# Macaron decoder layer on one core: an add moved from VectorE to GpSimd, output-projection groups of 2, 3, 3 row tiles, and a new order of copies and weight splits ahead of attention

## The diff under test

AttMerge's add goes from VectorE to GpSimd, which now also waits for the landing of what it adds. The groups of the output projection are (0, 1), (2, 3, 4), (5, 6, 7) in place of (0, 1, 2), (3, 4), (5, 6, 7), and the norm steps beside them follow. Ahead of attention the last latent columns and the swap of the rotary key come ahead of value tiles 4 to 6; the weight of head 3 (`n_a[3]`) is split ahead of the first attention step, not after the third; and SyncE copies the rotary key first and loads that weight afterwards.

```diff
@@ AttMerge
-    def add(self, dve, d):
-        dve.wait_ge(self.S["prod_done"], d + 1)
+    def add(self, pool, d):
+        pool.wait_ge(self.S["prod_done"], d + 1)
+        pool.wait_ge(self.landed[d % 5], 32 * (d // 5 + 1))
         x = self.sum[:, d % 2, :]
-        self.nc.vector.tensor_tensor(x, x, self.other[d % 5], ALU.add).then_inc(self.S["add_done"], 1)
+        self.nc.gpsimd.tensor_tensor(x, x, self.other[d % 5], ALU.add).then_inc(self.S["add_done"], 1)
@@ OutProjection
-    GROUPS = ((0, 1, 2), (3, 4), (5, 6, 7))
+    GROUPS = ((0, 1), (2, 3, 4), (5, 6, 7))
@@ out_steps
-    first, count = ((0, 3), (3, 2))[g - 1]
+    first, count = ((0, 2), (2, 3))[g - 1]
@@ sync
-                w.load(sp, att.n_a[3])
                 att.key_rope_copy(sp)
-                for n in att.n_a[4:] + am.n[0:5]:
+                for n in att.n_a[3:] + am.n[0:5]:
                     w.load(sp, n)
@@ scalar
-                att.v_hi(act, 4)
-                att.v_hi(act, 5)
                 lat.columns_hi(act, NT - 1)
-                att.v_hi(act, 6)
+                for t in range(4, NT - 1):
+                    att.v_hi(act, t)
...
                 w.hi(act, att.n_a[2])
+                w.hi(act, att.n_a[3])
                 for n in range(last_step + 2):
                     att.act_step(act, n)
-                    if n % HEAD_TILES == 2 and n // HEAD_TILES < HEADS:
+                    if n % HEAD_TILES == 2 and 0 < n // HEAD_TILES < HEADS:
                         w.hi(act, heads[n // HEAD_TILES + 3])
@@ gpsimd
+                for d in range(DK):
+                    am.add(pool, d)
@@ vector
-                att.v_lo(dve, 4)
-                att.v_lo(dve, 5)
                 lat.columns_lo(dve, NT - 1)
-                att.v_lo(dve, 6)
+                lat.swap(dve, 1)
+                for t in range(4, NT - 1):
+                    att.v_lo(dve, t)
                 att.unit_dve(dve, units[2])
-                lat.swap(dve, 1)
...
                 w.lo(dve, att.n_a[2])
+                w.lo(dve, att.n_a[3])
...
                     am.product(dve, d)
-                    am.add(dve, d)
                     w.lo(dve, outs[d + 3])
```

## What the kernel has to compute

```python
D_MODEL = 1024; SEQ = 1024; D_FF = 2816; MLA_HEADS = 8
QK_NOPE = 64; QK_ROPE = 32; V_HEAD = 64; Q_LORA = 384; KV_LORA = 256

def reference(...):
    h = _half_ffn(x, ffn1_pre_g, ffn1_w_gate, ffn1_w_up, ffn1_w_down, ffn1_post_g)
    u = _rmsnorm(h, mix_pre_g)
    c_q, c_kv, k_rope_raw, xb, yb, gate_mla, gate_lru = jnp.split(u @ w_in, split_points, axis=-1)
    o_mla = _mla_branch(c_q, c_kv, k_rope_raw, ...)   # latent attention, causal, 8 heads
    o_lru = _rglru_branch(xb, yb, ...)                # conv, gates, linear scan
    merged = jax.nn.sigmoid(gate_mla) * o_mla + jax.nn.sigmoid(gate_lru) * o_lru
    h = h + _rmsnorm(merged @ w_out, mix_post_g)
    return _half_ffn(h, ffn2_pre_g, ffn2_w_gate, ffn2_w_up, ffn2_w_down, ffn2_post_g)
```

## The kernel as it stood

| | |
|---|---|
| time, median of 3 (lowest to highest) | 2345.13 us (2344.86 to 2346.64) |
| the profiled execution, its own time | 2344.86 us |
| its span in the profile | 2342.7 us |
| PE / DVE / ACT / POOL busy | 94% / 53% / 41% / 14% |
| chain that ended last | PE 86%, DVE 6%, POOL 3%, ACT 2%, issue 2% |
| mean granted TensorE clock | 0.98 |

### Profiler output for the unedited kernel

One profiled execution on the slowest core, in us unless ns is written; L12 is line 12 of the kernel. 1 busy time (PEld: TensorE's weight loads), 2 busy tenths in 40 slices (PEclk: granted clock), 3 DMA queues, 4 the chain that ended last, 5 costly groups with the idle time before them and its releaser, 6 DMA issues.

```text
span 2342.7 us, 26128 instructions
## 1 busy us (share of the span) xinstructions
PE 2212.4 (94%) x10101; PEld 1835.3 (78%) x10101; DVE 1237.8 (53%) x1604; ACT 954.3 (41%) x1529; POOL 326.5 (14%) x369
## 2 busy tenths in 40 slices
PE   4999999999998999999998888988699999999997
PEld 3888888888887888888987777776588888888886
DVE  7556655543636666212214887757755555543444
ACT  5343333333424777211324666334433333332332
POOL 5000000000402222000013555124300000000020
PEclk8999999999999999999999999999799999999999
DMA  3222222155342212222311001355122222235342
GB/s 117 73 72 63 73 70 76 56 199 174 118 144 67 53 49 57 70 74 82 102 40 36 9 10 67 136 180 171 45 72 63 73 70 77 71 115 205 103 151 90
DMA packets 198596, 209.48 MB, mean 89 GB/s; under 512 B 22277, under 2 KB 159562, under 8 KB 198474
## 3 DMA queue, kind: packets, MB, share of 16 engines
q1 hardware_dynamic: 198474, 207.81, 28.1%
HBM read 174.75 MB, written 32.51 MB: 88 GB/s over the span
## 4 chain that ended last, share of the span: by engine, by line
PE 86%; DVE 6%; POOL 3%; ACT 2%; issue 2%; DMA 0%; POOLq 0%; SPq 0%; ACTq 0%; DVEq 0%
PE ps L88 28%; PE ps L90 28%; PE ps L89 28%; PE ps L1987 1%; PE ps L1955 1%; POOL a_rot L1872 1%; ACT a_probs L1931 1%; DVE ff_t L98 1%; PE ps L357 1%; DVE a_s L1921 1%; DVE entry_y L342 0%; DVE w_lo L98 0%; DVE a_pt L98 0%; ACT entry_squares L282 0%; POOL entry_x L325 0%
## 5 line engine op out<-in xcount | busy, mean ns | idle before, releaser
L98 DVE TENSOR_TENSOR w_lo<-w_raw,w_hi 128x1024 fp32r<-128x1024 f32 (+3 forms) x169 | 207.3, 1229 | 271.6 <-ACT w_hi L94 271.2
L88 PE MATMUL ps<-ff_t,ff_w_hi 128*128 128x512 f32 x704 | 275.0, 391 | 15.8 <-DVE ff_t L98 15.8
L98 DVE TENSOR_TENSOR ff_w_lo<-ff_raw,ff_w_hi 128x512 fp32r<-128x512 f32 x264 | 182.8, 694 | 191.5 <-ACT ff_w_hi L94 191.4
L89 PE MATMUL ps<-ff_t,ff_w_hi 128*128 128x512 f32 x704 | 274.8, 390 | 0.0
L90 PE MATMUL ps<-ff_t,ff_w_lo 128*128 128x512 f32 x704 | 274.7, 390 | 0.0
L88 PE MATMUL ps<-w_hi,ff_hs 128*128 128x512 f32 x672 | 262.0, 390 | 6.4 <-DVE ff_hs L98 6.4
L90 PE MATMUL ps<-w_hi,ff_hs 128*128 128x512 f32 x672 | 261.5, 389 | 0.0
L89 PE MATMUL ps<-w_lo,ff_hs 128*128 128x512 f32 x672 | 261.4, 389 | 0.0
L94 ACT ACTIVATE w_hi<-w_raw 128x1024 fp32r<-128x1024 f32 (+3 forms) x169 | 169.9, 1009 | 189.5 <-PE ps L90 173.5
L94 ACT ACTIVATE ff_w_hi<-ff_raw 128x512 fp32r<-128x512 f32 x264 | 165.0, 628 | 186.2 <-PE ps L90 180.7
L88 PE MATMUL ps<-ff_b,ff_w_hi 128*128 128x512 f32 x528 | 207.7, 393 | 9.9 <-issue 8.3
(11 more groups left out here) (277 smaller groups left out, 4057.1 us busy)
## 6 DMA issues: line engine op xcount, KB each, us to landing
w_raw<-in_ffn_w_down_dram SPq DMA_DIRECT2D x88, 512.0 KB, 3.5
ff_raw<-in_ffn_w_gate_dram SPq DMA_DIRECT2D x44, 512.0 KB, 4.0
ff_raw<-in_ffn_w_up_dram SPq DMA_DIRECT2D x44, 512.0 KB, 3.9
w_raw<-in_w_in_dram SPq DMA_DIRECT2D x32, 512.0 KB, 4.0
w_raw<-in_w_out_dram SPq DMA_DIRECT2D x24, 512.0 KB, 3.5
spill_scratch<-ff_st SPq DMA_DIRECT2D x44, 256.0 KB, 2.8
ff_h<-spill_scratch SPq DMA_DIRECT2D x4, 2048.0 KB, 10.0
entry_x<-in_x_dram SPq DMA_DIRECT2D x8, 512.0 KB, 7.0
```

The lines of the kernel that those rows point to most:

```text
L88: pe.matmul(out, lh, rh, start=start, stop=False, skip_group_check=go_on)
L89: pe.matmul(out, lh, rl, start=False, stop=False, skip_group_check=go_on)
L98: return nc.vector.tensor_tensor(lo, src, as_f32(hi), ALU.subtract)
```

## A guess before measuring

PE was taken as busy 94% of the span, so only its few waits could move. Attention's start +5.5, output projection +3 and add 0 were summed as +8, say +7 us: 2352 us, range 2344 to 2358.

## Measured

New time over old: 1.0067, so slower.

The changed kernel takes 2362.3 us (median of 4 runs, 2359.62 to 2364.76) against 2345.89 us before (2344.86 to 2348.84): a ratio of 1.0067, 95% interval 1.005 to 1.0085, so 16.4 us slower. Its profiled execution took 2362.34 us, with a span of 2360.6 us and a mean granted clock of 0.975 (before 2342.7 us and 0.982).

A forecast was written before the change was run, and what follows sets the result against it.

The forecast's parts named there:

- the start of attention: First exponential moves from 1278.3 to about 1284.5 us; nearly all stays, less 0.5 us for the split: +5.5 us.
- the output projection: First group waits 7 us for its last weight chunk, second group -8, third about +4; together +3 us.
- its best case: Weights arrive in time at both places; second group's 8.1 and 4.5 us waits go, not returning in third: about 2336 us.
- the weight's wait: Start of attention: head 3's weight, loaded behind the rotary key's copies, lands near 1283 us, delaying the first exponential.
- The earlier swap and columns bring the key part about 1 us forward: Ahead of attention: low part of the rotary key, done at 1276.9 us before, comes about 1 us earlier.
- the add's price of 0: Merge: the add takes about 2.4 us on GpSimd, not 1.2, beside PE's 5.4 us per chunk: 0.
- the regrouping: Output projection with groups of 2, 3, 3 tiles: a 7 us weight wait, -8 and about +4, together +3 us.
- The waits behind the norms: Output projection: second group's transpose waits and low clock mostly go, -8 us; third group, with three norms, about +4.

## Afterwards

### Why the prediction named the right direction and too small a loss

The forecast was 7 us slower (range 1 us faster to 13 us slower); measured was 16.4 us slower. The main cause of the loss is two things, together 14 of the 16.4 us. ScalarE waits 6.9 us for head 3's weight, now loaded behind the copies of the rotary key, ahead of the first exponential of attention: this order alone, in the kernel before, cost 5.9 us (2353.16 against 2347.29). And the add on GpSimd holds VectorE's subtracts, from 1.22 to 3.42 us each: with the add alone put back on VectorE the changed kernel took 2358.08 us, 4.2 us less. With both undone it took 2349.47 us, 2.2 over before. How the 14 us divide is open: the add put back gained 4 us (2362.3 to 2358.08) with the weight loaded late and 9 us (2358.24 to 2349.47) with it loaded early.

The forecast's terms (5.5 us for the start of attention, 3 for the output projection, 0 for the add) come to 8.5 us and were taken as 7; its best case, waits of 8.1 and 4.5 us gone, comes to 2332.5 us and not 2336.

**Right: the weight's wait.** The forecast had the weight land 7 us after the key's low part, behind the copies, with 5.5 us of loss for the start of attention. The trace shows 1280.98 to 1287.72, 6.7 us. That the late start is kept was assumed; with this order alone 5.9 of 7.4 us were.

**Wrong: "The earlier swap and columns bring the key part about 1 us forward".** It came 2.2 us later, counted from the first key unit (18.4 us against 16.3). VectorE now makes five column operations, a copy and the swap ahead of value tile 4, and TensorE may not write value tile 6 before tile 4 has left its bank. The longest such wait of TensorE was 0.9 us before and is 3.8 us after:

```profile
PE ps L88 <- DVE a_v L98: 3.8, 1, 3.8
```

and then it pays a second time, in TensorE's rows right behind that wait:

```profile
1268.39 0.80 PE L88 MATMUL ps<-w_hi,ckv 128*128 128x512 f32 x1 [3.75 <-DVE a_v L98]
1268.98 0.63 PE L89 MATMUL ps<-w_lo,ckv 128*128 128x512 f32 x1
...
1274.52 0.40 PE L90 MATMUL ps<-cq,w_lo 128*128 128x512 f32 x1
```

Until 1274.1 matmuls start 0.43 us apart, with a granted clock of 0.50, the lower of the two clock levels, 1.2 GHz; after that 0.23 us. Before, GpSimd's sum for the key waited for the swap and held what followed it. It is ready sooner now (7.5 us after the first key unit, before 12.9), but TensorE's units 2 and 3 (head 0's queries and the first keys, for the second half of the sequence) moved back by more and arrive last: ScalarE copies the second key unit 15.2 us after the first, before 11.1. In the three kernels with the early columns whose low clock lasted only about 3 us the key part came 17.0 to 17.2 us after the first key unit, so this miss is worth 1 us with the short stretch and 2 us with the long one.

**Wrong, and the largest miss: the add's price of 0.** The forecast set 2.4 us of GpSimd beside the 5.4 us that TensorE needs per chunk, and so treated VectorE and GpSimd as independent. They are not: while GpSimd's add runs, VectorE's subtract stands, and ends 1.09 us after the add. The other way round GpSimd's add stands behind a weight's subtract that has begun: 2.77 us behind a 512-column one, 3.30 behind a 1024-column one. So a chunk with a 1024-column weight costs VectorE's product (1.1), the weight's subtract (1.1), then the add (2.3) and the subtract (1.1) one after the other, 5.8 us with the hand-over, more than TensorE's 5.45, and a chunk with a 512-column weight costs 5.29 us in place of 4.35. In the kernel before VectorE had caught up with TensorE by the eighth product and waited 0.64 us for it; now that product comes 35.6 us after the first in place of 30.7, and VectorE sets the pace. The last chunk's split is then late, behind it in ScalarE's program stand the splits of three w_out chunks, and the loads that wait for the end of the merge go out 44.2 us after the first product, before 38.2. With the add back on VectorE they are at 38.2 again and the stage from first product to last tile fell from 153.0 to 148.2 us; with only half of the add on GpSimd it fell to 148.2 as well, and the subtract to 2.31 us. The trace of before already had the sign, in the norms beside the output projection (VectorE's rows, then GpSimd's):

```profile
1564.74 2.78 DVE L98 TENSOR_TENSOR w_lo<-w_raw,w_hi 128x1024 fp32r<-128x1024 f32 x1 [0.78 <-ACT w_hi L94]
1572.69 3.36 DVE L342 SCALAR_TENSOR_TENSOR entry_y<-entry_x,n_rstd,entry_gain 128x1024 f32<-128x1024 f32 x1 [0.44 <-POOL n_rstd L319]
```

```profile
1564.04 2.40 POOL L325 TENSOR_TENSOR entry_x<-entry_x,entry_y 128x1024 f32<-128x1024 f32 x1 [1.40 <-DVE entry_y L332]
1572.63 2.33 POOL L325 TENSOR_TENSOR entry_x<-entry_x,entry_y 128x1024 f32<-128x1024 f32 x1
```

The weight's subtract took 2.78 us and the gain operation (line 342) 3.36, where each takes 1.2 and 1.35 alone, and both ended 1.1 us after the add beside them.

The Trainium skill, in "SBUF — State Buffer", section "Who interferes with whom", says that VectorE's instructions with two SBUF inputs contend with GpSimd's instructions that read SBUF, and that the one issued second "fully blocks". The rows here agree: the blocked subtract ended 1.09 us after the add at either length of it (3.42 and 2.31 us). The merge's second product, which reads PSUM and SBUF, is the only one that ran beside an add (GpSimd's first, from 1504.55 us on), and it kept its length:

```profile
1504.98 1.21 DVE L2118 TENSOR_TENSOR b_sum<-b_in,ps 128x1024 f32<-128x1024 f32 x1
```

The Trainium skill's "GPSIMD Engine Reference", section "4.1 Engine selection", puts a two-input elementwise operation on GpSimd at about twice VectorE's time; from 1529.5 to 1531.83 the add took about 2.3 us against 1.22.

**About right: the regrouping, forecast +3 us.** Alone it took 2348.78 against 2347.16 us (ratio 1.0007, 0.9997 to 1.0017), and its stage in the trace grew by 3.5 us. The 7 us wait for the last w_out chunk came out at 7.1. Why it cannot arrive sooner: its load stands behind 3 MB of other loads that SyncE issues once the merge has ended, so a shorter first group only reaches the wait sooner. The waits behind the norms were forecast at 8 us less in the second group and 4 more in the third, 4 less in all; the waits for transposes fell by 4.5 us, from 10.1 to 5.6.

### What to carry to other kernels

Before an elementwise operation moves to GpSimd, list which VectorE instructions with two SBUF operands will run beside it and add their times to its own: here a move that freed 1.2 us of VectorE per chunk made its next subtract 2.2 us longer, and a chunk of 4.35 us became one of 5.29. In an in-order engine's program, a split or load put ahead of a chain is as late as the slowest thing its transfer waits for on the issuing queue; follow that queue's order first. A stage made shorter in front of a transfer with a fixed arrival turns its saving into a wait.

### What the runs showed of the hardware

- VectorE's float32 subtract of 128x1024 with both operands in SBUF stops beside a GpSimd add: alone it takes 1.22 us, and 3.42 us beside a 1024-column add, 2.31 us beside a 512-column add, each ending 1.09 us after the add.
- It goes both ways: the GpSimd add of 1024 columns took 2.77 us when a 512-column subtract of VectorE had just begun, 3.30 us when it was a 1024-column one, in the same loop.
- After TensorE's idle 3.75 us ahead of value tile 6, it ran 5.7 us with matmuls 0.43 us apart, against 0.23 us otherwise. All five kernels with the early columns have this wait (3.75 to 3.80 us) and the low clock after it, for about 3 us in three of them and 5.7 in two; in the three others the wait there is 0.8 us and the granted clock stays at 1.00.
- Attention, with nearly the same code, took 212.3 to 216.6 us over the eight profiled kernels of this study, with a granted clock between 0.93 and 1.00 in its 100 us stretches: single traces carry no difference below some 4 us there.
